# Scale slots first: the setup, the first mixer and two places of the routed mixture rewritten in a two-model decoder

## The chip, the cores and the metric

The kernel runs on one core of a Trainium2 chip. The metric is device time in microseconds (us) for one execution of the whole program, as the median of several runs. The engines are named as in the profile: PE (matmul), PEld (its weight loads), DVE (vector), ACT (activation functions), POOL (general), and SP, whose queue issues nearly all transfers. A float32 matmul leaves two records in the trace, so that "x80" in a row of PE stands for 40 matmuls of the program.

## What is computed

A sequence of 256 tokens of width 1024 goes through two layers of one model and then one layer of another, all in float32. The change touches the start of the first model's layers and the route to its mixture of experts.

```python
c_act = jax.nn.silu(c)
for l in range(DEPTH):                                   # DEPTH = 2
    mod = c_act @ ada_w[l] + ada_b[l]                    # 6 x 1024 numbers
    sh_a, sc_a, g_a, sh_f, sc_f, g_f = jnp.split(mod, 6, axis=-1)
    h = modulate(rms_norm(x, attn_norm_g[l]), sh_a, sc_a)   # h * (1 + scale) + shift
    mix = hybrid_mixer(h, positions, w_in[l], ...)
    x = x + g_a[:, None, :] * mix
    h = modulate(rms_norm(x, ffn_norm_g[l]), sh_f, sc_f)
    f = swiglu(...) if l % 2 == 0 else moe_swiglu(...)   # 8 experts, top 2
    x = x + g_f[:, None, :] * f
return rms_norm(x, final_norm_g)

def hybrid_mixer(h, positions, w_in, ...):
    proj = h @ w_in
    c_q, c_kv, k_r, f_q, f_k, f_v, f_logit = jnp.split(proj, cuts, axis=-1)
    q = rms_norm(c_q) @ w_uq;  kv = rms_norm(c_kv) @ w_ukv   # rope on parts of q and on k_r
    ...                                                  # two attentions, joined, @ w_o
```

## The kernel before

Activations stand with channels on the partitions: `k.xT` and `k.hT` are eight tiles of 128 channels by 256 tokens. Weights come in slots of 1 MB (128 x 2048) through a ring of 14 slots in the order of one stream. A slot of a mixer's input weights holds two output tiles of 128 columns for all eight depth tiles, so a tile costs eight matmuls. SP issues the transfers in program order; a slot that is still owned by an earlier reader is waited for.

Each stage is a block of five engine programs written by hand, and the next block starts when all five have ended. The program order of each engine sets all the order there is.

`stage_setup` makes the first 2048 numbers of the first layer's modulation (shift, then scale) on DVE: for each of eight slots two products of 1024 with the activated condition row, summed along the row (`dve_modulation`, one column of `k.mod` per product). Then come the bias and `k.amp` = (1 + scale) x norm gain. Meanwhile ACT squares x, PE sums the squares with a matrix of ones (`norm.bank`), and ACT and DVE make the inverse root in `k.rstd[:, 0]`.

`stage_mixer` runs for both layers (`l`). Its first block makes all projections: `items` lists 30 results, the first four the latents and the rest (query latent in two tiles, key latent, and a mixed tile with forget logits and the shared key part), 4 to 7 the second attention's queries, 8 to 21 queries, keys and values out of the latents, and 22 to 29 more tiles. PE writes them to five banks in turn (`banks`), and an item waits until ACT has copied out the one five before it (`tile_out`). After item 4 come three matmuls that sum the squares of the latents (`latent_sums`, L719); DVE and ACT make the roots from them, and items 8 on wait for the scaled latents (`lat_ready`). DVE also makes the angles of the rotary embedding (`dve_angles`, L951 to L963, with Sin on ACT), the running sum of the forget gate, the rotations of q and k, and in layer 0 the remaining twelve modulation slots (`modulation`, twelve slots in a ring of four, with the condition row loaded again into `ada_c` and put through Silu by ACT, L741).

In layer 1 the latent tiles are "led": `plain` = x times amp is multiplied before the norm is known, DVE scales the tiles by the inverse root from the banks (`led_tiles`), and ACT adds shift times weight as a bias (`led_shift`). In layer 0 that isn't so: DVE scales x to `k.hT` (L506), ACT adds the shift (L512), and PE makes items 0 on from it.

The routed mixture of the second layer (`stage_blocks` with `WideRoute`) finds each token's two experts on PE and DVE, gathers 96 token rows for the first expert in three row blocks of 32 (`pe_gather_rows`, L1693), and DVE transposes them and adds the shift (`dve_turn_gathered`, L1704 and L1714). Then each expert's gate, up and down products follow (`pe_project`, L1735), in which each weight piece is used for the three row blocks. `row_places` (L1951 to L1959) says where each token's row goes for the later experts; POOL scatters the rows by it.

## Time and profile before

| | |
|---|---|
| median of 3 runs | 2322.0 us (2320.07 to 2325.22) |
| the profiled execution | 2323.23 us, its span 2321.4 us |
| PE busy | 2144.6 us, 92% of the span |
| DVE, ACT, POOL busy | 666.9, 312.8, 50.4 us |
| setup | 0 to 34.8 us |
| first mixer, projections | 35.2 to 104.7 us |
| second mixer, projections | 474.0 to 538.9 us |
| route and first expert's gather | 604.7 to 614.8 us |
| HBM | 315 GB/s over the span |

A stage lasts until its last engine has ended, so the engine that ends last in a block, and what it waited for, says what the block is bound by. Busy time of an engine that ends early costs nothing. The clock granted to PE stands in the windows as a share of full speed: 1.00 is 2.4 GHz, 0.50 is 1.2 GHz.

### The profile page before, as it was taken

To read this page: it belongs to the slowest core of one execution; us is meant where nothing else is said; L and a number is where in the kernel's file an instruction comes from. 1 tells how busy PE (TensorE), PEld (TensorE's weight loads), DVE (VectorE), ACT (ScalarE), POOL (GpSimd) and SP (SyncE) were. 2 spreads that over 40 slices of the span, in tenths; PEclk is the share of its full clock that TensorE was granted. 3 is DMA by queue.
4 is the path that set the end of the run, shared out by engine and by line. 5 is a ranking of instruction groups with operands and counts; after the bars stand their busy time and mean duration, and the time that the engine had idled before them with its cause. 6 is when DMAs were issued, how large, how long until landed. Compare 5 with 4: busy or idle time off the path is not lost. (4 is left out here: it accounts for less than half of the span.)

```text
span 2321.4 us, 46153 instructions
## 1 busy us (share of the span) xinstructions
PE 2144.6 (92%) x21220; PEld 1303.6 (56%) x21220; DVE 666.9 (29%) x1376; ACT 312.8 (13%) x700; POOL 50.4 (2%) x51
## 2 busy tenths in 40 slices
PE   6999999989999999999999999999999997777776
PEld 5888888877534444353535343578889862212221
DVE  6863222355410101101101012237644331111110
ACT  2431000144100000000000000232242110000000
POOL 1010000110100000000000000100000000000000
PEclk9999999999999999999999999999999999777777
DMA  9668654701899999999999999643410689999998
GB/s 398 269 254 345 252 205 204 328 20 63 329 415 400 419 399 419 397 420 395 420 388 420 393 420 417 253 156 133 155 59 4 273 354 421 421 421 421 421 421 361
DMA packets 112779, 734.99 MB, mean 317 GB/s; under 512 B 13888, under 2 KB 17376, under 8 KB 37952
## 3 DMA queue, kind: packets, MB, share of 16 engines
q1 hardware_dynamic: 110640, 724.99, 77.1%
q8 instruction: 170, 2.79, 0.5%
q0 software_dynamic: 1152, 4.19, 0.5%
q10 hardware_dynamic: 784, 2.75, 0.3%
q14 instruction: 33, 0.27, 0.0%
HBM read 721.36 MB, written 10.10 MB: 315 GB/s over the span
## 5 line engine op out<-in xcount | busy, mean ns | idle before, releaser
L1735 PE MATMUL bank<-ring,moe_xg 128*32 128x512 f32 (+1 forms) x6144 | 580.1, 539 | 1.8 <-DMA ring<-wide 1.1
L1735 PEld LDWEIGHTS bank<-ring,moe_xg 128*32 128x32 f32 x6144 | 199.0, 110 | 377.7 <-issue 369.4
L1746 PE MATMUL bank<-ring,moe_turned 128*32 128x256 f32 x5376 | 291.5, 379 | 0.0
L1746 PEld LDWEIGHTS bank<-ring,moe_turned 128*32 128x32 f32 x5376 | 174.7, 110 | 117.1 <-issue 3.1
L1228 PE MATMUL bank<-h_chan,ring 128*128 128x256 f32 x832 | 181.8, 379 | 0.3 <-PEq L863 0.3
L1228 PEld LDWEIGHTS bank<-h_chan,ring 128*128 128x128 f32 x832 | 158.0, 190 | 22.1 <-issue 0.7
L1933 DVE TENSOR_TENSOR moe_hidden<-moe_silu,bank 128x512 f32<-128x512 f32 (+1 forms) x48 | 26.9, 617 | 481.8 <-PE bank L1735 481.8
L2255 PE MATMUL bank<-ring,late 128*32 128x512 f32 x648 | 102.7, 740 | 47.3 <-DMA ring<-stream 47.1
L2724 PE MATMUL bank<-h_chan,ring 128*128 128x256 f32 x624 | 137.2, 380 | 0.0
L2724 PEld LDWEIGHTS bank<-h_chan,ring 128*128 128x128 f32 x624 | 118.0, 190 | 18.9 <-issue 3.3
L1212 PE MATMUL bank<-dense_hidden,ring 128*128 128x256 f32 x448 | 98.8, 379 | 0.0
L1212 PEld LDWEIGHTS bank<-dense_hidden,ring 128*128 128x128 f32 x448 | 85.1, 190 | 11.6
L1884 DVE COPY moe_y<-bank 32x256 f32<-32x256 f32 x48 | 20.0, 416 | 248.6 <-PE bank L1746 248.1
L2255 PEld LDWEIGHTS bank<-ring,late 128*32 128x32 f32 x648 | 16.7, 118 | 123.6 <-DMA ring<-stream 96.3
L1792 ACT ACTIVATE moe_silu<-bank 128x512 f32<-128x512 f32 (+1 forms) x48 | 22.6, 545 | 431.6 <-PE bank L1735 431.6
L2255 PE MATMUL bank<-late 128*32 128x512 f32 x320 | 55.4, 785 | 26.9 <-DMA late<-stream 26.9
L333 DVE CUSTOM_DVE_ANT_0 ada_product<-ada_slots,ada_c 128x1024 f32<-128x1024 f32 x56 | 68.5, 1224 | 18.1 <-DMA ada_slots<-stream 16.7
L698 PE MATMUL bank<-h_chan,ring 128*128 128x256 f32 x320 | 72.3, 387 | 0.3 <-PEq L1152 0.3
L2321 DVE TENSOR_TENSOR moe_hidden<-late,bank 128x512 f32<-128x512 f32 x8 | 5.5, 687 | 231.5 <-PE bank L2255 231.5
L2278 PE MATMUL bank<-ring,tab_sb 128*32 128x512 f32 x304 | 50.8, 764 | 22.7 <-DMA ring<-stream 22.7
L698 PEld LDWEIGHTS bank<-h_chan,ring 128*128 128x128 f32 x320 | 62.3, 195 | 10.5 <-issue 1.7
L1875 ACT ACTIVATE moe_y<-bank 32x256 f32<-32x256 f32 x48 | 18.1, 376 | 354.2 <-PE bank L1746 353.8
(491 smaller groups left out, 2048.6 us busy)
## 6 DMA issues: line engine op xcount, KB each, us to landing
ring<-stream SPq DMA_DIRECT2D x240, 1024.0 KB, 20.8
ring<-wide SPq DMA_DIRECT2D x240, 1024.0 KB, 20.2
ring<-wide SPq DMA_DIRECT2D x128, 768.0 KB, 18.8
late<-stream SPq DMA_DIRECT2D x40, 1024.0 KB, 27.0
ada_slots<-stream SPq DMA_DIRECT2D x28, 1024.0 KB, 7.2
last_slots<-stream SPq DMA_DIRECT2D x16, 1024.0 KB, 27.2
spare_slot<-stream SPq DMA_DIRECT2D x9, 1024.0 KB, 27.1
h_chan<-stream SPq DMA_DIRECT2D x8, 1024.0 KB, 27.2
```

Of the source, the lines that this page charges most:

```text
L333: mul = k.nc.vector.tensor_tensor_reduce(product, w[:, i * D:(i + 1) * D], c_row, 1.0, 0.0, ALU.mult, ALU.add, accum_out=k.mod[:, l, at:at ...
L698: mm = nc.tensor.matmul(b[:, 0:T], w[:, t, i * P:(i + 1) * P], k.hT[:, t, :], start=(t == 0), stop=(t == DT - 1))
L1212: mm = nc.tensor.matmul(k.bank[t // 2][:, (t % 2) * T:(t % 2) * T + T], w[:, f, t * P:(t + 1) * P], hidden[:, c % 2, f, :], start=(c == 0 ...
L1228: mm = nc.tensor.matmul(b[:, f * T:(f + 1) * T], w[:, t, f * P:(f + 1) * P], k.hT[:, t, :], start=(t == 0), stop=(t == DT - 1))
L1735: mm = self.k.nc.tensor.matmul(banks[r][i * TILE:(i + 1) * TILE, 0:width], self.m.xg[:, r, t * TILE:(t + 1) * TILE], w[:, i, :], start=(t ...
L1746: mm = self.k.nc.tensor.matmul(self.sum_bank[r][q * TILE:(q + 1) * TILE, :], self.m.turned[:, r, n * TILE:(n + 1) * TILE], w[:, f2, q * T: ...
L1792: k.nc.scalar.activation(m.silu[:, r, 0:self.span[c]], self.gate_bank[r][:, 0:self.span[c]], ACT.Silu)\
L1884: last = self.k.nc.vector.tensor_copy(self.m.y[r * TILE:(r + 1) * TILE, q * T:(q + 1) * T], self.sum_bank[r][q * TILE:(q + 1) * TILE, :])
L1933: v.tensor_tensor(m.hidden[:, r, 0:self.span[c]], m.silu[:, r, 0:self.span[c]], self.up_bank[r][:, 0:self.span[c]], ALU.mult).then_inc(*se ...
L2255: mm = k.nc.tensor.matmul((self.gate_bank if j < self.per_proj else self.up_bank)[own, :], m.xg[:, t, own], w[:, i, e, :], start=(t == 0), ...
L2278: mm = k.nc.tensor.matmul(k.bank[half][own, :], m.turned[:, f, own], w[:, i, e, :], start=(f == 0), stop=(f == 3))
L2724: mm = nc.tensor.matmul(b[:, 0:T], lhsT, rhs, start=(t == 0), stop=(t == DT - 1))
```

## The change

*Order of the slots.* The stream holds the first layer's scale slots ahead of its shift slots. In the setup SP also issues four slots of the mixer's weights, two between the other transfers and two behind the last shift slot; before, two were issued there, behind the router's weights. The table `tab` moves behind x.

*Setup.* When the four scale slots are done, DVE makes the amp and `plain` = x times amp. PE, after 14 filler matmuls on the condition row, makes the four latent tiles from `plain` into banks 1 to 4, with the eight sums of squares between the first tile's matmuls. The shift slots follow on DVE, and a column `pick_rows` is made from the identity.

*First mixer.* Both layers now have four led tiles. In layer 0 the shift's part is made by row sums: PE multiplies the two slots by columns of the shift, spread over 32 columns, in four partition groups (`shift_rows`); DVE copies the 128 x 512 result out, and PE folds the four groups with `pick_rows` into one column per tile (`fold_rows`, after item 4). DVE scales the led tiles, copies the folded shift, and ACT goes on as in layer 1. The latent sums follow item 5 in layer 0. The angles, and modulation slots 0 and 1, move behind the scaling of the latents, the angles for both layers; ACT's two Sins move from after item 1 to after item 9.

*Routed mixture.* The route has 10 filler matmuls where it had 8 and three more ahead of the gather. DVE turns the gathered rows ahead of `row_places`. The first expert runs four weight pieces for row block 0 before it waits for blocks 1 and 2.

```diff
@@ -354,12 +355,12 @@
                                           ALU.add, ALU.mult))
-def stage_setup(k, loads, nxt, side):
+def stage_setup(k, loads, nxt, side, plain, pick_rows):
...
             for j in range(4):
                 loads.load(sp, j)
-            sp.dma_start(k.tab[:, :], k.dram["tab"][:, :]).then_inc(*x_arrived.up(16))
             sp.dma_start(k.xT[:, :, :], k.dram["xT"][:, :, :]).then_inc(*x_arrived.up(16))
-            for j in range(4, loads.n):
+            nxt.load(sp, 0)
+            sp.dma_start(k.tab[:, :], k.dram["tab"][:, :]).then_inc(*small.up(16))
+            loads.load(sp, 4)
+            nxt.load(sp, 1)
+            for j in range(5, loads.n):
                 loads.load(sp, j)
+            for j in (2, 3):
+                nxt.load(sp, j)
             sp.dma_start(k.router["router1"], k.dram["router1"][:, :, :]).then_inc(*k.counter("router_arrived").up(16))
-            nxt.load(sp, 0)
-            nxt.load(sp, 1)
             side.head(sp)
 
         @block.scalar
         def _(act):
...
-            act.wait_ge(*x_arrived.at(32))
+            act.wait_ge(*x_arrived.at(16))
...
+            act.wait_ge(*small.at(48))
             norm.act_root(act)
...
         @block.tensor
         def _(pe):
-            pe.wait_ge(*x_arrived.at(32))
-            for t in range(DT):
+            def sum_of(t):
                 norm.pe_sum(pe, t, norm.bank, t == 0, t == DT - 1)
-            keep_warm(k, k.bank[7], 32)
+
+            pe.wait_ge(*act_step.at(1))
+            loads.ready(pe, 3)
+            for _ in range(14):
+                nc.tensor.matmul(k.bank[7][:, 0:P], c_row[:, 0:P], c_row[:, 0:P], start=True, stop=True)
+            for n, bank in enumerate(MIXER_LEAD(k)):
+                w = slot_tiles(nxt.ready(pe, n // 2))
+                for t in range(DT):
+                    if n == 0:
+                        pe.wait_ge(*plain_ready.at(t + 1))
+                    nc.tensor.matmul(bank[:, 0:T], w[:, t, (n % 2) * P:(n % 2) * P + P], plain[:, t, 0:T],
+                                     start=(t == 0), stop=(t == DT - 1))
+                    if n == 0 and t >= 3:
+                        pe.wait_ge(*small.at(48))
+                        sum_of(t - 3)
+                if n == 0:
+                    for t in range(DT - 3, DT):
+                        sum_of(t)
 
         @block.vector
         def _(dve):
             link = linker(dve, k.counter("dve_step"))
             dve.wait_ge(*act_step.at(1))
-            dve_modulation(k, dve, loads, range(6), 0, c_row, product, link)
+            dve_modulation(k, dve, loads, range(4), 0, c_row, product, link, 4)
+            dve_bias(k, 0, slice(8, 16), link)
+            dve_amp(k, 0, 0, link)
+            dve.wait_ge(*x_arrived.at(16))
+            for t in range(DT):
+                nc.vector.tensor_scalar(plain[:, t, 0:T], k.xT[:, t, :], k.amp[:, 0, 0, t:t + 1], None, ALU.mult)\
+                    .then_inc(*plain_ready.up())
+            dve.wait_ge(*small.at(48))
+            link(nc.vector.tensor_reduce(pick_rows[:, :], k.t("ident").rearrange("p (q e) -> p e q", q=4)[:, 0:1, :],
+                                         AX, ALU.add))
+            dve_modulation(k, dve, loads, range(4, 5), 0, c_row, product, link, -4)
             norm.dve_inverse(dve, link)
-            dve_modulation(k, dve, loads, range(6, ADA_FIRST), 0, c_row, product, link)
-            dve_bias(k, 0, slice(0, 2 * ADA_FIRST), link)
-            dve_amp(k, 0, 0, link)
+            dve_modulation(k, dve, loads, range(5, ADA_FIRST), 0, c_row, product, link, -4)
+            dve_bias(k, 0, slice(0, 8), link)
...
-        LED = 4 if l else 0
+        LED = 4
+        row_sums, fold_bank = k.bank[6], k.bank[7][:, 0:LED]
+        rows_out, fold_done, shift_out = S("rows_out"), S("fold_done"), S("shift_out")
...
                     sp.dma_start(ada_c, k.dram["c_row"].partition_broadcast(P)).then_inc(*S("ada_arrived").up(16))
-                    for j in range(2, 10):
+                    for j in range(4, 10):
                         loads.load(sp, j)
...
                         for t in range(DT):
-                            if n == 0:
+                            if n == LED and not l:
                                 pe.wait_ge(*S("h_ready").at(t + 1))
...
+                def shift_rows():
+
+                    for j in range(2):
+                        w = slot_tiles(loads.ready(pe, j))
+                        for t in range(DT):
+                            q, col = t % QUADS, k.mod[:, l, t:t + 1].broadcast_to([P, TILE])
+                            mm = nc.tensor.matmul(row_sums[q * TILE:(q + 1) * TILE, j * T:(j + 1) * T], col, w[:, t, :],
+                                                  start=(t < QUADS), stop=(t >= QUADS), skip_group_check=True)
+                        mm.then_inc(k.used, 1)
+
+                def fold_rows():
+
+                    pe.wait_ge(*rows_out.at(1))
+                    for n in range(LED):
+                        mm = nc.tensor.matmul(fold_bank[:, n:n + 1], rows[:, n * P:(n + 1) * P], pick_rows[:, :],
+                                              start=True, stop=True)
+                    mm.then_inc(*fold_done.up())
+
                 if not l:
-                    keep_warm(k, k.bank[7], 5)
+                    shift_rows()
                 for n in range(LED, len(items)):
                     if n == 8:
                         pe.wait_ge(*lat_ready.at(2))
                     if n == 16:
                         pe.wait_ge(*lat_ready.at(3))
                     product(n)
-                    if n == 4:
+                    if n == 4 and not l:
+                        fold_rows()
+                    if n == (4 if l else 5):
                         latent_sums()
 
...
                     elif n < LED:
+                        if n == 0 and not l:
+                            act.wait_ge(*shift_out.at(1))
                         own, bias = led_tiles[:, n, :], led_shift[:, n:n + 1]
...
                         a(vf[:, i, half * T:half * T + T], b[:, 0:T], ACT.Copy).then_inc(*tile_out.up())
-                    if n == 1:
+                    if n == 9:
                         act.wait_ge(*S("angle_ready").at(1))
                         a(sin[:, :], sin[:, :], ACT.Sin)
                         a(cos[:, :], cos[:, :], ACT.Sin).then_inc(*S("trig_ready").up())
-                    if n == 5:
+                    if n == (5 if l else 6):
                         act.wait_ge(*lat_var.at(1))
...
 
-                if l:
-                    for n, bank in enumerate(MIXER_LEAD(k)):
+                if not l:
+                    norm.dve_scale(k.hT, k.amp[:, l, 0, :], norm.scaled)
+                    dve.wait_ge(*loads.done(1))
+                    v.tensor_copy(rows, row_sums[:, 0:2 * T]).then_inc(*rows_out.up())
+                for n, bank in enumerate(MIXER_LEAD(k)):
+                    if l:
                         link(v.tensor_copy(led_shift[:, n:n + 1], bank[:, T:T + 1]))
-                        v.tensor_tensor(led_tiles[:, n, :], bank[:, 0:T], k.rstd[:, 0, :], ALU.mult)\
-                            .then_inc(*lead_scaled.up())
-                else:
-                    norm.dve_scale(k.hT, k.amp[:, l, 0, :], norm.scaled)
-                dve.wait_ge(*S("small_arrived").at(16))
-                dve_angles(k, link, cos, sin, scratch[:, 0, :], scratch[:, 1, :], k.t("freq1"))
-                v.tensor_copy(scratch[:, 2, :], cos[:, :]).then_inc(*S("angle_ready").up())
-                modulation(0, 1)
+                    v.tensor_tensor(led_tiles[:, n, :], bank[:, 0:T], k.rstd[:, 0, :], ALU.mult)\
+                        .then_inc(*lead_scaled.up())
+                if not l:
+                    dve.wait_ge(*fold_done.at(1))
+                    v.tensor_copy(led_shift[:, :], fold_bank).then_inc(*shift_out.up())
+
+                def angles():
+                    dve.wait_ge(*S("small_arrived").at(16))
+                    dve_angles(k, link, cos, sin, scratch[:, 0, :], scratch[:, 1, :], k.t("freq1"))
+                    v.tensor_copy(scratch[:, 2, :], cos[:, :]).then_inc(*S("angle_ready").up())
+
...
                                        ALU.mult).then_inc(*lat_ready.up())
+                angles()
+                modulation(0, 1)
                 modulation(2, 3)
...
         mm.then_inc(*self.logits_turned.up())
-        keep_warm(k, k.bank[4], 8)
+        keep_warm(k, k.bank[4], 10)
         pe.wait_ge(*self.chosen_ready.at(1))
...
         pe.wait_ge(*self.tok_ready.at(4))
+        keep_warm(k, self.tok_banks[0][0], 3)
         pe.wait_ge(*k.counter("picks_ready").at(1))
 
...
 
     def pe_project(self, pe, g, first, banks, width, depth=range(DT)):
-        for t in depth:
+        ahead = 0
+        if first == 0 and not self.looped:
+            ahead = 4
+        passes = [(t, [0]) for t in range(ahead)]
+        passes += [(t, range(1, self.blocks) if t < ahead else range(self.blocks)) for t in depth]
+        for n, (t, rows) in enumerate(passes):
             w = self.loads.ready(pe, first + t, g).rearrange("p (i n) -> p i n", i=QUADS)
-            for r in range(self.blocks):
-                if first == 0 and t == 0 and r == 1 and not self.looped:
-                    pe.wait_ge(*self.xg_ready.at(g * 2 + 2))
+            if ahead and n == ahead:
+                pe.wait_ge(*self.xg_ready.at(g * 2 + 2))
+            for r in rows:
                 for i in range(QUADS):
                     mm = self.k.nc.tensor.matmul(banks[r][i * TILE:(i + 1) * TILE, 0:width],
                                                  self.m.xg[:, r, t * TILE:(t + 1) * TILE], w[:, i, :], start=(t == 0),
                                                  stop=(t == DT - 1))
-            mm.then_inc(self.loads.used, 1)
+            if n >= ahead:
+                mm.then_inc(self.loads.used, 1)
 
...
             route.dve(dve, link)
+            main.dve_turn_gathered(dve)
             row_places(k, m, link)
-            main.dve_turn_gathered(dve)
...
-        add(x["ada_w"][l].T.reshape(24, 2, P, D).transpose(0, 2, 1, 3).reshape(24, P, SLOT))
+        ada = x["ada_w"][l].T.reshape(24, 2, P, D).transpose(0, 2, 1, 3).reshape(24, P, SLOT)
+        add(ada[[4, 5, 6, 7, 0, 1, 2, 3] + list(range(8, 24))] if l == 0 else ada)
```

DVE in the first mixer's projections, before: `posi` are the positions, L333 is a modulation slot's product, L817 and L819 scale the latents.

```order
L506 SCALAR_TENSOR_TENSOR h_chan<-x_chan,amp,rstd 128x256 x8
L951 CAST score<-posi 128x256 [waits small_arrived]
...
L804 COPY score<-cos 128x256 [waits dve_step]
L333 ISA pT,mod<-ring,score 128x1024 [waits late_slot_arrived0,act_step]
...
L807 TENSOR_SCALAR score<-pT,vec_sb 8x256 [waits tile_out,late_slots_used]
L812 TENSOR_SCALAR rstd<-bank 128x256 [waits sums_ready]
L814 RECIPROCAL rstd<-rstd 128x512 [waits dve_step]
L819 SCALAR_TENSOR_TENSOR pT<-pT,vec_sb,rstd 128x256
L333 ISA pT,mod<-ring,score 128x1024 [waits late_slot_arrived2]
```

The same engine and place, now: L853 copies the row sums out, L857 scales the led tiles, L861 copies the folded shift.

```order
L536 SCALAR_TENSOR_TENSOR h_chan<-x_chan,amp,rstd 128x256 x8
L853 COPY plain<-bank 128x512 [waits slots_used]
L857 TENSOR_TENSOR pT<-bank,rstd 128x256 x4
L861 COPY sums<-bank 128x4 [waits y_done]
L869 TENSOR_SCALAR score<-pT,vec_sb 8x256 [waits tile_out]
L874 TENSOR_SCALAR rstd<-bank 128x256 [waits sums_ready]
L876 RECIPROCAL rstd<-rstd 128x512 [waits dve_step]
L881 SCALAR_TENSOR_TENSOR pT<-pT,vec_sb,rstd 128x256
L1015 CAST score<-posi 128x256 [waits small_arrived]
...
L866 COPY score<-cos 128x256 [waits dve_step]
L334 ISA pT,mod<-ring,score 128x1024 [waits late_slot_arrived0,act_step]
```

The angles and the first two slots stood ahead of the latents' roots and now stand behind them.

ACT at the same place, before; L741 is the Silu of the condition row, L760 and L761 square and copy the first latent tile.

```order
L512 ACTIVATE h_chan<-h_chan,mod 128x256 [waits scaled] x8
L741 ACT_TABLE_LOAD
L741 ACTIVATE score<-score 128x1024 [waits ada_arrived]
L760 ACTIVATE score<-bank 128x256 [waits tile_done]
L761 ACTIVATE pT<-bank 128x256
L773 ACTIVATE sin<-sin 128x256 [waits angle_ready]
```

And now; L810 and L811 are the led tiles' square and copy.

```order
L542 ACTIVATE h_chan<-h_chan,mod 128x256 [waits scaled] x8
L794 ACT_TABLE_LOAD
L794 ACTIVATE score<-score 128x1024 [waits ada_arrived]
L810 ACTIVATE score<-pT,sums 128x256 [waits max_ready,state_out]
L811 ACTIVATE pT<-pT,sums 128x256
L799 ACTIVATE qm<-bank 128x256 [waits tile_done] x2
L828 ACT_TABLE_LOAD
L828 ACTIVATE sin<-sin 128x256 [waits angle_ready]
```

The Silu keeps its place ahead of the first tile, and the Sins stand among the queries.

SP, before, from the last setup transfers on: the six ring slots behind the router are two of the mixer and four of the late modulation.

```order
L139 DMA ring<-stream 128x2048 x4
L376 DMA router_w<-router 128x256
L139 DMA ring<-stream 128x2048 [waits slots_used] x2
L652 DMA posi<-pos 128x256
L656 DMA score<-c_row 128x1024
L139 DMA ring<-stream 128x2048 [waits slots_used] x6
```

And now, from x on.

```order
L373 DMA x_chan<-xT 128x2048
L375 DMA tab_sb<-tab 128x1028
L139 DMA ring<-stream 128x2048 [waits slots_used]
L139 DMA ring<-stream 128x2048 x3
L139 DMA ring<-stream 128x2048 [waits slots_used] x2
L382 DMA router_w<-router 128x256
L685 DMA posi<-pos 128x256
L689 DMA score<-c_row 128x1024
L139 DMA ring<-stream 128x2048 [waits slots_used] x4
```

Two slots that were issued behind the positions and the condition row are now issued ahead of them.

## Rows read from the trace of the kernel before

**Rows 1.** DMA issues in 0 to 110 us: count, size, us to landing.

```profile
score<-c_row SPq DMA_DIRECT2D x1, 512.0 KB, 11.7
posi<-pos SPq DMA_DIRECT2D x1, 128.0 KB, 10.8
```

**Rows 2.** Windows: stretch, busy (instructions) by engine, granted clock, DMA share, GB/s.

```profile
30.00:35.00 5.00, 2.92 (x27) 2.73 (x25) 4.54 (x10) 0.00 (x0) 0.00 (x0) 1.00 1.01 419
```

**Rows 3.** Timeline, first mixer: start, us, engine, line, operation [idle before, releaser].

```profile
34.55 0.17 DVE L353 SCALAR_TENSOR_TENSOR amp<-mod,vec_sb 128x8 f32<-128x8 f32 x1
35.25 1.35 PE L323 MATMUL bank<-tab_sb 128*128 128x128 f32 x10 [2.32 <-PEq L365]
36.44 17.50 PE L698 MATMUL bank<-h_chan,ring 128*128 128x256 f32 x80
46.06 0.29 DVE L951 CAST score<-posi 128x256 f32<-128x256 int32 x1 [7.53 <-DMA posi<-pos]
47.31 1.06 ACT L741 ACTIVATE score<-score 128x1024 f32<-128x1024 f32 x1 [6.91 <-DMA score<-c_row]
48.27 0.37 ACT L760 ACTIVATE score<-bank 128x256 f32<-128x256 f32 x1
...
55.53 0.34 DVE L807 TENSOR_SCALAR score<-pT,vec_sb 8x256 f32<-8x256 f32 x1
56.56 0.86 DVE L812 TENSOR_SCALAR rstd<-bank 128x256 f32<-128x256 f32 x2
57.46 3.35 DVE L814 RECIPROCAL rstd<-rstd 128x512 f32<-128x512 f32 x1
62.31 0.48 DVE L819 SCALAR_TENSOR_TENSOR pT<-pT,vec_sb,rstd 128x256 f32<-128x256 f32 x1
69.97 0.41 DVE L823 TENSOR_TENSOR score<-score 8x256 f32<-8x256 f32 x1 [2.23 <-ACT score L782]
...
103.64 0.17 DVE L353 SCALAR_TENSOR_TENSOR amp<-mod,vec_sb 128x8 f32<-128x8 f32 x1
104.35 0.38 ACT L770 ACTIVATE vf<-bank 128x256 f32<-128x256 f32 x1 [3.07 <-PE bank L701]
105.04 3.69 PE L993 MATMUL bank<-km,qm 96*128 96x256 f32 x16 [0.73 <-PEq L649]
```

**Rows 4.** Timeline, second mixer: latent sums and what stands around them.

```profile
474.02 3.69 PE L698 MATMUL bank<-h_chan,ring 128*128 128x256 f32 x16 [0.32 <-PEq L1152]
476.39 1.28 ACT L773 ACT_TABLE_LOAD   x1
477.70 1.86 DVE L952 TENSOR_SCALAR score<-score,tab_sb 128x256 f32<-128x256 f32 x1
486.14 1.22 PE L719 MATMUL bank<-score,tab_sb 128*128 128x256 f32 x2 [7.56 <-ACT score L755]
487.15 12.66 PE L698 MATMUL bank<-h_chan,ring 128*128 128x256 f32 x48
499.65 4.48 PE L706 MATMUL bank<-pT,ring 128*128 128x256 f32 x20
```

**Rows 5.** Windows in the first attention, the second mixer and the route.

```profile
110.00:120.00 10.00, 9.18 (x77) 7.42 (x77) 9.67 (x40) 7.74 (x28) 0.00 (x0) 1.00 0.01 2
482.00:484.00 2.00, 0.00 (x0) 0.00 (x0) 1.83 (x6) 0.00 (x0) 0.00 (x0) 0.50 0.08 4
611.00:612.00 1.00, 1.00 (x16) 0.65 (x12) 0.85 (x5) 0.65 (x1) 0.00 (x0) 0.50 0.00 0
```

**Rows 6.** Timeline, routed mixture: the gather and the first expert's first products.

```profile
610.56 4.48 PE L1693 MATMUL bank<-moe_h_tok,moe_pick 128*32 128x256 f32 x48 [0.57 <-DVE moe_pick L1569]
614.84 1.07 PE L1735 MATMUL bank<-ring,moe_xg 128*32 128x512 f32 x8
616.60 19.95 PE L1735 MATMUL bank<-ring,moe_xg 128*32 128x512 f32 x184 [0.69 <-DVE moe_xg L1714]
```

More of the change, by code:

```diff
@@ L229 @@
           "lead_scaled": "state_out", "plain_last": "y_done",
+          "rows_out": "state_done", "fold_done": "y_done", "shift_out": "max_ready",
           "front_out": "mid_out", "x_done": "o_done", "x_out": "o_out"}
@@ L361, in stage_setup @@
     act_step = k.counter("act_step")
-    x_arrived = k.counter("x_arrived")
+    x_arrived, plain_ready = k.counter("x_arrived"), k.counter("plain_ready")
     c_row, product = (k.hT[:, i:i + 4, :].rearrange("p t n -> p (t n)") for i in (0, 4))
@@ L602, with stage_mixer @@
 UQ, UKV = 4, 5
-def stage_mixer(k, l, loads, nxt, norm, nxt_norm, side=None, lead=None, route=None):
+def stage_mixer(k, l, loads, nxt, norm, nxt_norm, side=None, lead=None, route=None, pick_rows=None):
     nc = k.nc
@@ L636, in stage_mixer @@
         ends = [n + 1 == len(items) or items[n + 1][1] != items[n][1] for n in range(len(items))]
-        LED = 4 if l else 0
+        LED = 4
+        row_sums, fold_bank = k.bank[6], k.bank[7][:, 0:LED]
+        rows_out, fold_done, shift_out = S("rows_out"), S("fold_done"), S("shift_out")
+        rows = None if l else lead.plain[:, :, :].rearrange("p t n -> p (t n)")[:, 0:2 * T]
         led_tiles = pT[:, 1, :, :].rearrange("p h n -> p (h n)").rearrange("p (t n) -> p t n", t=4)
@@ L3619, in program @@
         k.router["router1"] = early.enter_context(nc.sbuf_tensor("router1_w", [P, DT, TILE], F32))[:, :, :]
-        stage_setup(k, loads["ada"], after("ada"), late_ada)
+        pick_rows = early.enter_context(nc.sbuf_tensor("pick_rows", [P, 1], F32))
+        stage_setup(k, loads["ada"], after("ada"), late_ada, plain, pick_rows)
         norms = {name: (TokenNorm if name in ("moe1", "moe2") else StreamNorm)(k, k.bank[b]) for name, b in (
@@ L3623, in program @@
         stage_mixer(k, 0, loads["mix0"], after("mix0"), norms["mix0"], norms["dense"], late_ada,
-                    Lead(k, plain, k.amp[:, 0, 1, :], k.mod[:, 0, 24:32]))
+                    Lead(k, plain, k.amp[:, 0, 1, :], k.mod[:, 0, 24:32]), pick_rows=pick_rows)
         mixer_lead = Lead(k, plain, k.amp[:, 1, 0, :], k.mod[:, 1, 0:8])
```

## The prediction

> **What bounds the kernel now.** The page comes first: PE is busy for most of the span, and up to the last mixture PE carries each stage in turn; in that mixture transfers end last. So an edit early in the kernel is worth what it moves the start of the next stage, and the shift reaches the end whole. The timeline, stage by stage, gives it.
>
> First mixer, projections. PE works without a gap from 36.44 us [rows 3]. DVE waits for the positions until 46.06 and ACT for the condition row until 47.31 [rows 3]: both transfers stand behind the slots issued before them, 10.8 and 11.7 us from issue to landing [rows 1], while DMA moves 419 GB/s [rows 2]. DVE then works almost without rest to 103.81, ACT copies the last tile out by 104.73, and attention starts on PE at 105.04 [rows 3]. PE and DVE are both full here, so taking work from PE alone buys nothing.
>
> Second mixer. PE idles 7.56 us before the third latent sum [rows 4]: ACT has stopped at its Sin, for which DVE is still making angles, and the square that PE needs stands behind the Sin. In the gap the granted clock falls to 0.50 [rows 5], the lower of its two levels (1.2 GHz).
>
> Wide mixture. The 24 gather matmuls take 4.48 us, with the granted clock at 0.50 [rows 5, 6], and the second row block of the first expert waits until 616.60 [rows 6].
>
> **Setup and first mixer.** *Setup.* Four 1 MB slots of the mixer, which came last or later, now stand ahead of the other rows, two of them ahead of the last shift slots. Two slots are 2.1 MB, at 419 GB/s 5.0 us [rows 2]. PE has 32 tile and 8 sum matmuls, 17.5 us by the row with 40 of them [rows 3], from about 21.4 (an estimate from the bytes ahead of the first mixer slot), and ends near 39. DVE has three slots left when the norm's root comes near 29, and ends there too, against 34.7 [rows 3]. The mixer starts 4.3 us later with 32 of its matmuls made, 14.0 us of PE's work. The exact start matters little, as the next step shows.
>
> *What ACT waits for.* The positions and the condition row are still issued at the start of the mixer, and two more slots than before now precede them. The condition row lands at 47.3 + 5.0 = 52.3. ACT's first tile stands behind its Silu of that row. The new work ends before it: DVE's scaling, the shift rows, tile 4, the fold and the copy of the shift reach about 46. The sixteen 32-column matmuls of the shift rows are not in this trace; at the price of full ones they take 7.0 us, and with tile 4 (3.5) and four fold matmuls (1.75) they would end at 51.8, so their price is nothing at either end.
>
> *Where PE then waits.* Item 5 writes the bank of led tile 0 and waits for ACT's copy of it: 52.3, 0.96 to the first square [rows 3], two activations: 54.15. PE idles from 46 to 54. In the second mixer an idle of 7.56 us is followed by a sum that takes 1.0 where 0.44 is usual, and by 24 matmuls that take 12.5 where 10.5 is usual [rows 4]: 2.6 us lost at the lower clock. I take the same here. Item 5 and the three sums (3.5 + 1.3 + 2.6) end at 61.55.
>
> *DVE's chain.* Variances 0.9 and reciprocal 3.35 [rows 3] reach 65.8. ACT's root stands behind item 6: PE to 65.05, two copies of 0.38 [rows 3], a table load of 1.28 [rows 4], the root about 0.6 (between 0.37 for 256 elements and 1.06 for 1024 [rows 3]): 67.8. Three scalings of 0.48 end at 69.2, against 62.8 before [rows 3]. Then comes all that used to fill the wait: angles and two modulation slots ran from 46.06 to 55.53, 9.5 us; the rest ran from 62.7 to 103.8 with 2.2 idle [rows 3], 38.9. DVE ends at 117.6, and nothing covers this tail, as PE is through near 108. Attention starts at 117.9 instead of 105.04: **+12.9**. Queued behind DVE's waits are SP's forget rows, the last side slots and the output weights; DVE takes a side slot each 2.5 us, about the pace at which one lands, and the weights have the whole attention.
>
> *Attention's start.* PE has then idled some 9 us and begins its 8 products (3.69 us [rows 3]) at the lower clock. By the second mixer that loses at most 2.6; some of it DVE hides, the fuller engine there (9.67 of 10 us [rows 5]). Between 0 and 2.6 I take **+2.2**, near the measured loss, since DVE's first operation needs these products.
>
> **Second mixer.** Angles now stand behind the latents for both layers. Item 4 (3.5), three sums (1.3) and items 5 to 7 (10.5) follow one another from 474.02 and end at 489.3, where the queries start, against 499.65 [rows 4]: -10.3. DVE's latents must be there by then: its forget operations now run beside POOL's memsets, where a small operation took 1.86 us [rows 4]; with two such the chain ends near 488. The Sin now sits between the queries: a table load of 1.28 [rows 4] and two Sins, of which some 0.45 reaches PE through the banks. Net **-9.85**, within -9 and -10.3.
>
> The Trainium skill, "ScalarE: Activation LUTs", What ACT_TABLE_LOAD costs, puts a switch of tables at about 2.66 us with the drain behind the load. The load here is 1.28 [rows 4]; by the page's figure the whole sum would come out 1.4 us worse, an estimate.
>
> **The two mends.** Filler matmuls are to keep the clock up through the route, and DVE turns the gathered rows before the row places. If the clock holds, the gather takes 2.6 us, from 610.7 to 613.3; block 0 is ready at 612.6, and its four passes, 0.86 each (1.07 with the tail [rows 6]), run to 616.7, by which time block 1 is turned. Before, one pass was done at 616.60: three passes, **-2.45**. If the clock doesn't hold, the gather ends near 615.1, and -0.6 is left. The row places and POOL's scatter come some 4 us later; their first reader is the load of the next expert's rows, queued on SP behind slots that PE frees in seven turns of 2.6 us.
>
> **Sum.** 12.9 + 2.2 - 9.85 - 2.45 = +2.8 us on a span of 2321.4. That execution took 2323.2, 1.2 above the median of 2322.0. On the median this is **2325**.
>
> **Rivals.** *The condition row isn't delayed* and lands at 47.3. All of the first mixer comes 5.0 us earlier, and PE's idle shrinks to 3 us, after which, as after the 2.32 us before 35.25 [rows 3], matmuls would run at full pace: another 2.6. That is 2317, faster. For it: it is half a slot in size and goes to another tile. Against: in this trace it waited its turn [rows 1].
> The Trainium skill, "DMA: Bandwidth & Descriptors", Queues, rings and completion order, says that completion is not first in, first out per issuing engine, though each ring is taken in order. The first half would give this rival, the second the forecast; the landing times here agree with the second.
>
> *The filler doesn't hold the clock* in the route: +1.85, 2327. For it: between the two fillers stand only tiny matmuls still. Against: the stretch without filler is shorter.
>
> *The first attention stays at the lower clock*, the slower side: PE is busy 9.18 of 10 us there, with short gaps [rows 5]. Twenty such us at half rate would cost up to 15, 2340. It decides once the low clock lasts 4 us longer than I took, of which half is lost. Against: in the second mixer the 24 matmuls after the gap lost 2.0 of 10.5 us, so the clock came back within them.
>
> **How the numbers follow.** Forecast 0.50, undelayed row 0.12, clock not held 0.20, cold attention 0.13, something else 0.05. Within 0.2% is about what a measurement of this kernel can't tell from no change: 2317.4 to 2326.6. Faster: the first rival and a little of the rest, 0.12. Slower: cold attention, half of the unheld clock and the upper end of the forecast, 0.35. Same: 0.53. The range runs from the first rival, 2317, to 2331, which takes in the upper ends of attention's start and of the mends; left out is mostly cold attention.
>
> **What would show it.** First mixer: ACT's Silu of the condition row near 52, PE idle before item 5, DVE last with its end near 118, and attention's first products slow. A Silu near 47 is the first rival. Second mixer: no gap at the latent sums, and queries 15.3 us after the stage's first matmul instead of 25.6. Wide mixture: granted clock 1.00 through the gather. A first mixer that isn't some 13 us longer, or a second that isn't 10 shorter, makes the prediction wrong.

## The result

The changed kernel takes 2332.2 us (median) against 2321.8 before, a ratio of 1.0041 with an interval of 1.0030 to 1.0051: slower, by 10.5 us where 2.8 were forecast, and 1.2 us above the upper end of the range. The traces differ by 10.9 us at the start of PE's last group of products. Behind that start the changed trace takes another 1.6 us to its end, 8.3 us against 6.7; all eight traces with the setup turned over take 8.2 to 9.5 there, the five without 6.6 to 6.9, and nothing here shows why. Where the 10.9 us come from, stretch by stretch, by the starts of the groups of matmuls named:

| stretch | before, us | changed, us | difference | forecast |
|---|---|---|---|---|
| span's start to first attention | 105.04 | 118.31 | +13.27 | +12.9 |
| attention, to its output projection | 30.96 | 33.74 | +2.78 | +2.2 |
| second mixer, first matmul to the keys' products | 33.27 | 23.68 | -9.59 | -9.85 |
| route's fillers to the turn behind the first expert's gate products | 30.12 | 27.66 | -2.46 | -2.45 |
| from there to the last expert's down products | 814.80 | 820.53 | **+5.73** | 0 |
| from there to the last mixture's first products | 435.25 | 436.29 | +1.04 | 0 |
| from there to the last products | 428.19 | 428.36 | +0.17 | 0 |

These are the rows of PE behind the table (start, length, line, operation, and the idle time before with what ended it), first those of the kernel before that were not shown:

```profile
136.00 3.69 PE L876 MATMUL bank<-h_chan,ring 128*128 128x256 f32 x16 [0.30 <-PEq L983]
507.29 1.89 PE L708 MATMUL bank<-pT,ring 128*128 128x256 f32 x8
606.36 2.03 PE L323 MATMUL bank<-tab_sb 128*128 128x128 f32 x16
636.48 0.42 PE L1811 MATMUL bank<-tab_sb,moe_pick 128*96 128x128 f32 x2
...
1404.72 2.78 PE L1735 MATMUL bank<-ring,moe_xg 128*32 128x512 f32 x24 [0.98 <-DMA ring<-wide]
1407.67 10.51 PE L1735 MATMUL bank<-ring,moe_xg 128*32 128x512 f32 x96 [0.17 <-DMA ring<-wide]
1451.28 36.44 PE L1746 MATMUL bank<-ring,moe_turned 128*32 128x256 f32 x672
1886.53 1.06 PE L2255 MATMUL bank<-spare_slot,late 128*32 128x512 f32 x8
2314.72 1.99 PE L2294 MATMUL bank<-posi,rstd 128*128 128x256 f32 x8 [0.81 <-DVE rstd L2332]
```

And the timeline of the changed kernel, of PE, and of ACT and DVE in the first mixer:

```profile
42.37 3.72 PE L731 MATMUL bank<-h_chan,ring 128*128 128x256 f32 x16
45.93 0.95 PE L770 MATMUL bank<-pick_rows,plain 128*128 128x1 f32 x8
52.23 1.06 ACT L794 ACTIVATE score<-score 128x1024 f32<-128x1024 f32 x1 [6.59 <-DMA score<-c_row]
54.23 6.02 PE L731 MATMUL bank<-h_chan,ring 128*128 128x256 f32 x14 [7.35 <-ACT pT L811]
69.01 0.48 DVE L881 SCALAR_TENSOR_TENSOR pT<-pT,vec_sb,rstd 128x256 f32<-128x256 f32 x1
...
117.61 0.17 DVE L354 SCALAR_TENSOR_TENSOR amp<-mod,vec_sb 128x8 f32<-128x8 f32 x1
118.31 6.83 PE L1057 MATMUL bank<-km,qm 96*128 96x256 f32 x16 [9.86 <-PEq L682]
152.05 3.69 PE L940 MATMUL bank<-h_chan,ring 128*128 128x256 f32 x16 [0.30 <-PEq L1047]
490.07 3.69 PE L731 MATMUL bank<-h_chan,ring 128*128 128x256 f32 x16 [0.32 <-PEq L1216]
493.60 1.46 PE L752 MATMUL bank<-score,tab_sb 128*128 128x256 f32 x6
505.25 4.48 PE L739 MATMUL bank<-pT,ring 128*128 128x256 f32 x20
513.75 1.89 PE L741 MATMUL bank<-pT,ring 128*128 128x256 f32 x8
612.80 2.48 PE L324 MATMUL bank<-tab_sb 128*128 128x128 f32 x20
617.13 2.80 PE L1758 MATMUL bank<-moe_h_tok,moe_pick 128*32 128x256 f32 x48
619.75 20.78 PE L1805 MATMUL bank<-ring,moe_xg 128*32 128x512 f32 x192
640.46 0.42 PE L1882 MATMUL bank<-tab_sb,moe_pick 128*96 128x128 f32 x2
...
1273.23 1.07 PE L1805 MATMUL bank<-ring,moe_xg 128*32 128x512 f32 x8 [0.57 <-DMA ring<-wide]
1275.70 69.79 PE L1805 MATMUL bank<-ring,moe_xg 128*32 128x512 f32 x744 [1.41 <-DMA ring<-wide]
1384.88 1.06 PE L1805 MATMUL bank<-ring,moe_xg 128*32 128x512 f32 x8 [1.41 <-DMA ring<-wide]
1387.36 40.53 PE L1805 MATMUL bank<-ring,moe_xg 128*32 128x512 f32 x360 [1.42 <-DMA ring<-wide]
1460.99 36.44 PE L1817 MATMUL bank<-ring,moe_turned 128*32 128x256 f32 x672
1897.28 1.07 PE L2326 MATMUL bank<-spare_slot,late 128*32 128x512 f32 x8
2325.64 1.99 PE L2365 MATMUL bank<-posi,rstd 128*128 128x256 f32 x8 [0.81 <-DVE rstd L2403]
```

In the first mixer the places named ahead are all there: the Silu at 52.23, PE's idle 7.35 us before item 5, DVE last with its end at 117.8, attention's first products slow, 6.83 us where [rows 3] have 3.69. In the second mixer the three sums run as one group, and the queries start 15.2 us after the first matmul. The route hands the first expert over 2.46 us sooner, as forecast. What was not forecast lies behind that: PE waits 4.8 us for slots in the last two experts, where before it waited 1.15. That is 3.7 of the 5.73 us. Behind the last of these waits the granted clock is 0.50 from 1388 to 1390 us, 0.80 and 0.74 in the stretches beside that and 1.00 again from 1392; this slows PE by 1.7 us at most, an estimate from 3.4 us at half speed.

The cause was sought where the eight experts' slots start to flow. POOL's scatter of the rows, the first of four issues before and now:

```profile
613.46 1.19 POOL L2016 DMA_INDIRECT rows<-moe_h_tok,moe_row_int  x1 [12.31 <-DVE moe_row_int L1959]
```
```profile
624.22 1.19 POOL L2087 DMA_INDIRECT rows<-moe_h_tok,moe_row_int  x1 [16.63 <-DVE moe_row_int L2030]
```

The windows (columns as in [rows 2]; the last three are granted clock, DMA share, GB/s), of the kernel before and of the changed one:

```profile
612.00:614.00 2.00, 2.00 (x24) 1.25 (x20) 1.26 (x6) 0.00 (x0) 0.54 (x1) 0.50 0.00 0
614.00:616.00 2.00, 1.90 (x24) 0.74 (x16) 0.86 (x2) 0.00 (x0) 1.61 (x2) 0.91 0.40 156
616.00:618.00 2.00, 1.40 (x16) 0.51 (x20) 1.76 (x9) 0.00 (x0) 1.47 (x2) 1.00 0.91 369
```
```profile
618.00:620.00 2.00, 2.00 (x40) 1.17 (x36) 0.88 (x2) 0.09 (x1) 0.00 (x0) 1.00 0.00 0
620.00:624.00 4.00, 4.00 (x40) 1.17 (x36) 3.52 (x16) 0.00 (x0) 0.00 (x0) 1.00 0.02 4
626.00:628.00 2.00, 2.00 (x24) 0.61 (x20) 0.00 (x0) 0.00 (x0) 1.64 (x2) 1.00 0.98 223
```

Before, the scatter had DMA to itself from 613.5 us until the first freed slot was asked for at 618.58. Now DMA stands idle from 614 to 625, the first slot is asked for at 625.14, and the scatter runs beside the slots: its four issues land after 10.5 us (median) instead of 4.2. Counted from the start of the route's fillers, the scatter starts after 11.4 us instead of 7.1, while the first slot is asked for after 12.3 us, where it was 12.2: the passes ahead over the first row block give no slot back. SP, in its turn, stands for it at the head of its queue, which the DMA queue's waits show:

```profile
SPq L1985 <- DMA rows<-moe_h_tok,moe_row_int: 8.7, 1, 8.7
```

### The profile page after: what moved, and what is told of

Read it like the earlier page. It is cut to its first block and busy times, and to the rows that moved or that the text cites. A ratio compares the mean times of both kernels' runs of the same rounds, so it can differ in the third digit from the quotient of the medians.

```text
span 2333.9 us, 46193 instructions
## 1 busy us (share of the span) xinstructions
PE 2149.9 (92%) x21224; PEld 1309.6 (56%) x21224; DVE 671.9 (29%) x1392; ACT 313.6 (13%) x700; POOL 50.3 (2%) x51
## 5 line engine op out<-in xcount | busy, mean ns | idle before, releaser
L1292 PE MATMUL bank<-h_chan,ring 128*128 128x256 f32 x832 | 181.8, 379 | 0.3 <-PEq L927 0.3
L1292 PEld LDWEIGHTS bank<-h_chan,ring 128*128 128x128 f32 x832 | 158.0, 190 | 22.1 <-issue 0.7
L2795 PE MATMUL bank<-h_chan,ring 128*128 128x256 f32 x624 | 137.2, 380 | 0.0
L2795 PEld LDWEIGHTS bank<-h_chan,ring 128*128 128x128 f32 x624 | 118.0, 190 | 18.9 <-issue 3.3
L731 PE MATMUL bank<-h_chan,ring 128*128 128x256 f32 x256 | 59.4, 393 | 7.7 <-ACT pT L811 7.4
L731 PEld LDWEIGHTS bank<-h_chan,ring 128*128 128x128 f32 x256 | 50.4, 198 | 16.6 <-issue 9.5
```

The source lines that it names most:

```text
L731: mm = nc.tensor.matmul(b[:, 0:T], w[:, t, i * P:(i + 1) * P], k.hT[:, t, :], start=(t == 0), stop=(t == DT - 1))
L1292: mm = nc.tensor.matmul(b[:, f * T:(f + 1) * T], w[:, t, f * P:(f + 1) * P], k.hT[:, t, :], start=(t == 0), stop=(t == DT - 1))
L2795: mm = nc.tensor.matmul(b[:, 0:T], lhsT, rhs, start=(t == 0), stop=(t == DT - 1))
```

## The experiments

Three theories for the 5.73 us. **A:** the scatter's transfers, 2.1 MB, moved out of idle DMA time into a stream that leaves no room for them. **B:** the four passes ahead, made for every expert, ask for slots before they land: all of PE's waits lie among those passes. **C:** SP's wait of 8.7 us delays the slots. Each run stands against the kernel before on the same chip.

| run | time, us | before, us | ratio (interval) |
|---|---|---|---|
| e1_places_first | 2329.7 | 2324.6 | 1.0023 (1.0013 to 1.0032) |
| e2_ahead_once | 2334.1 | 2324.6 | 1.0046 (1.0029 to 1.0063) |
| e6_rows_later | 2332.8 | 2322.3 | 1.0042 (1.0028 to 1.0056) |
| e7_places_last | 2324.6 | 2322.3 | 1.0008 (0.9999 to 1.0018) |
| e4_row_early | 2325.9 | 2324.6 | 1.0008 (0.9999 to 1.0018) |
| e5_warm_tail | 2332.2 | 2324.6 | 1.0038 (1.0024 to 1.0052) |
| f1_two_parts | 2312.5 | 2322.3 | 0.9957 (0.9943 to 0.9971) |
| f1_again | 2313.1 | 2322.4 | 0.9948 (0.9928 to 0.9968) |
| f3_no_fillers | 2312.7 | 2322.4 | 0.9947 (0.9927 to 0.9967) |
| f2_all_mended | 2317.2 | 2322.3 | 0.9979 (0.9969 to 0.9988) |
| f4_slots_in_turn | 2317.6 | 2322.4 | 0.9976 (0.9966 to 0.9987) |

**Row places first.**

```diff
-            main.dve_turn_gathered(dve)
             row_places(k, m, link)
+            main.dve_turn_gathered(dve)
```

> The changed kernel with the row places ahead of the turn again, as before; fillers and the four passes ahead stay. In the changed kernel the last expert's down products start at 1460.99 us, 9.71 later than before, though the first expert's gate products were only 3.98 later; 5.7 us went in between. Theory A, the scatter's transfers: POOL's four scatters of 2.1 MB ran before in a stretch in which DMA had nothing else, now (624 to 629 us) beside the ring's slots, and the stream that feeds the wide mixture is later by their time. Then the scatters move some 4 us forward here, the down products start near 1457.7 (1451.28 and the 6.44 by which the route is late), and the time falls by about 3.3 us. Theory B, the passes ahead ask for four slots of every expert earlier than they land: nothing changes, 1461. Theory C, SP stands 8.7 us at the head of its queue for the scatter and that alone delays the slots: all 5.7 us come back, 1455.3.

The time is 5.1 us above before, where the changed kernel is 10.5. Route to down products takes 843.86 us, 4.3 less than in the changed kernel and 3.35 less than the mean of 847.2 of the three traces with this place as the change has it (848.19, 846.72, 846.71). By the traces that is A's size (3.3 us) rather than C's (5.7). The times alone would speak for C, as they fall by 5.3 us, but each stands against other runs of the kernel before; the run with the next rows later decides.

**Four passes ahead for the first expert only.**

```diff
-            ahead = 4
+            ahead = 1 if g else 4
```

> The changed kernel with four passes ahead for the first expert only, and one for the seven others, as before; the row places stay behind the turn. PE's waits of 0.57, 1.41, 1.41 and 1.42 us for slots all lie among those passes, at the starts of the seventh and eighth expert. Theory B, the passes ahead cause them: they go, the last down products start near 1457.5, and the time falls by 3 to 3.5 us. Theory A, the stream itself is late by the scatter's transfers: the waits move to later slots of the eighth expert, where PE waited before the change too, the down products still start within 0.7 us of 1461.0, and the time stays.

The stretch takes 847.44 us, as in the three traces above, and the time stays 9.5 us above before. The waits still add up to 4.7 us, and most of them move to later slots of the eighth expert, as A has it (one of 0.64 us now stands ahead of down products):

```profile
1343.48 36.47 PE L1817 MATMUL bank<-ring,moe_turned 128*32 128x256 f32 x672 [0.64 <-DMA ring<-wide]
```

B falls: where PE waits is only where a late stream is noticed first.

**The next rows loaded six slots later.**

```diff
-                    if j == 20 and g + 1 < G:
+                    if j == 26 and g + 1 < G:
```

> The changed kernel with the loads of the next expert's rows six slots later in SP's order (ahead of slot 26 of an expert, not 20), so that SP no longer stands for the scatter. The measure is the stretch from the fillers of the route to the last expert's down products: 844.92 us before, 848.19 changed, 843.86 with the row places first, 846.7 in the two runs that change nothing here. Theory A, the scatter's transfers take their time out of the stream wherever SP stands: the stretch stays within 846 to 848.5, and the time stays. Theory C, SP's wait of 8.7 us is what delays the slots: the stretch falls to 844 or less, as with the row places first, and the time by 3 us.

SP no longer waits for the scatter at all, and the stretch is 848.49 us, the time 10.4 us above before. C falls.

**The kernel before with the row places last.** The first edit turned round, alone, in the kernel before.

> The kernel before with one edit: the row places behind the turn of the gathered rows, as the change has them; no fillers, no passes ahead. Theory A: the scatters start some 4 to 6 us later and fall beside the ring's slots; the stretch from the route's fillers to the last down products grows from 844.92 by 2 to 3.5 us, and so does the time. Rival: what the change lost in the wide mixture came from its other parts there (fillers, passes ahead), and the order of these two alone costs nothing: 844.9.

The time rises by 2.2 us, with an interval that still includes no change. The gather happened to run at full clock here, 2.80 us instead of 4.48, so the stretch from the fillers grew by 0.7 only; counted from the first expert's first product, it grew from 836.44 to 838.79, by 2.35. That measure sorts all traces. From the first expert's first product to the last down products, with the row places first: before 836.4, e1 836.8, f1 835.3, f1 again 835.7, f2 836.0, f3 836.9, f4 835.4. Last: changed 841.2, e2 840.5, e4 839.8, e5 839.8, e6 841.6, e7 838.8. The two groups don't meet, and their means lie 4.2 us apart. Matched by what else they have from the route on, the traces give 2.4 us (before and e7), 3.5 (e1 against the changed kernel, e4 and e5) and 4.8 (f2 and f4 against e2). So the place of the row places costs 2.4 to 4.8 us of the stream, wherever SP or PE then stand. That it does so by the scatter's transfers is what B and C leave, and what the windows show; no run moves the scatter alone. The size fits: 2.1 MB at the 419 GB/s of [rows 2] take 5.0 us, an estimate.

The Trainium skill, "DMA: Bandwidth & Descriptors", Queues, rings and completion order, says that a DMA engine takes turns between the queue rows that have work. The landing times agree: the same four scatters took 4.2 us (median) with DMA mostly to themselves and 10.5 beside SP's slots.

**The condition row ahead of the late slots.**

```diff
-            side.head(sp)
...
                     sp.dma_start(ada_c, k.dram["c_row"].partition_broadcast(P)).then_inc(*S("ada_arrived").up(16))
+                    side.head(sp)
                     for j in range(4, 10):
```

> The changed kernel with the first four late modulation slots issued behind the positions and the condition row instead of ahead of them. Theory of the prediction: ACT's Silu, which stood until 52.23 us for that row, is what keeps PE idle for 7.35 us before item 5, and DVE's chain and the end of the block hang on it. The row then lands near 45, the Silu is over before the folded shift is there (47.1), PE's gap shrinks to 1 to 1.5 us and its restart is at full clock, DVE ends near 109 instead of 117.8, and attention starts near 109.6 instead of 118.31: 8.7 us less. Rival: with the slots issued later DVE waits for them, and what the start gains is lost before the end: attention after 115.

The Silu is over at 46.3, PE's gap is 1.35 us instead of 7.35, and attention starts at 110.77, 7.54 us sooner. What is missing of the expected 8.7 fits the restart, which was slow even so: item 5 took 5.38 us for 3.7. The time falls from 10.5 to 1.3 us above before.

```profile
45.23 1.06 ACT L794 ACTIVATE score<-score 128x1024 f32<-128x1024 f32 x1
47.78 5.38 PE L731 MATMUL bank<-h_chan,ring 128*128 128x256 f32 x16 [1.35 <-ACT pT L811]
110.77 6.72 PE L1057 MATMUL bank<-km,qm 96*128 96x256 f32 x16 [9.84 <-PEq L681]
```

**Fillers ahead of the first attention.**

```diff
                     if n == (4 if l else 5):
                         latent_sums()
+                if not l:
+                    keep_warm(k, k.bank[7], 34)
```

> The changed kernel with 34 filler matmuls (some 9.2 us at 0.27 each) behind PE's last projection of the first mixer, in which PE otherwise waits 9.86 us for DVE. Theory: attention lost 2.78 us because its first products ran at the lower clock (6.83 us instead of 3.69). With the filler the eight products take 3.7 us, and the output projection starts 33.7 us after the products instead of 31.0 before the change and 33.74 in the changed kernel, that is 31.0 again: 2.8 us less. Rival: DVE, the fuller engine there, hid most of the slow products, or another cause (its own start, the table load of ACT at 118.27) took the time: less than 1 us comes back.

```profile
117.09 3.69 PE L1059 MATMUL bank<-km,qm 96*128 96x256 f32 x16 [2.25 <-PEq L682]
151.56 3.62 PE L947 MATMUL bank<-score,tab_sb 128*128 128x256 f32 x16
```

From the products to the squares of the output (line 947) it is 34.47 us, as before (34.49), against 37.27 in the changed kernel: 2.80 us back, all that attention had lost. The time follows, 7.7 us above before.

**Two parts of the change alone.** The kernel before with the angles moved in the second layer only (and ACT's Sins there), and the route's mends with the row places first and the four passes ahead for the first expert only. Here are the edits in the mixer; those in the route are left out.

```diff
-                    if n == 1:
+                    if n == (9 if l else 1):
...
+                if not l:
+                    angles()
                 modulation(0, 1)
...
+                if l:
+                    angles()
                 modulation(2, 3)
```

> The kernel before with two parts of the change alone: the angles behind the latents and the Sins behind item 9 in the second layer only, and the route's fillers with four passes ahead for the first expert, the row places staying first. Setup and first mixer are as before. By the traces the second mixer gives 9.6 us (queries' last products 23.7 us after the stage's first matmul instead of 33.3) and the route 1.1 us: 10.7 us faster than before. Rival: transfers bind the last mixture, and the start gained is lost to waits for them: less than half of it arrives.

2312.5 us, 9.8 faster than before: it beats both kernels. The second mixer takes 23.68 us, and from the fillers to the last down products it is 842.42, 2.5 less than before: the mends' forecast, once the scatter stays where it was. With four passes ahead for every expert, in e1, only 1.1 of it was left.

> The kernel with two parts of the change alone, once more, beside the two others on the same chip: 2312.5 us, 9.8 below the kernel before; gather 2.80 us.

2313.1 us, 9.4 faster, with 842.81 us in that stretch.

**The same without new fillers.**

> The kernel with two parts of the change alone, without its new fillers in the route (8 as before, none ahead of the gather). The gather took 4.48 us in the kernel before, at a granted clock of 0.50, and 2.80 in every kernel with the fillers, but 2.80 too in the one that only put the row places last, without fillers. If the fillers hold the clock, the gather takes 4.48 here and the time is 1 to 2 us longer than with them. If the clock there differs from execution to execution whatever stands ahead, or hangs on something else, the gather may take 2.80 here, and the two times agree.

The gather took 4.47 us, and the stretch 845.39, 2.6 to 3.0 more than with fillers; yet the median is the same, 2312.7. With fillers the gather took 2.80 in all ten traces; without, 4.48, 4.47 and 2.80. That the fillers hold the clock is likely; that the time gains by it isn't shown. No run has the angles alone, so what the route's mends add to the time isn't shown either: the 9.6 us of the second mixer are as much as the whole gain.

**Everything put right.** Row early, angles and one modulation slot in DVE's waits, 8 fillers ahead of attention, row places first, passes ahead once.

```diff
+                if not l:
+                    angles()
                 dve.wait_ge(*tile_out.at(4))
...
+                if not l:
+                    modulation(0)
                 dve.wait_ge(*lat_sum.at(1))
```

> The changed kernel with what the runs so far blame put right: the condition row ahead of the late slots, the angles and one modulation slot in DVE's two waits of the first mixer (3.0 and 3.7 us), 8 filler matmuls ahead of the first attention, the row places first, four passes ahead for the first expert only. Attention started at 110.77 with the row early; angles 4.4 and a slot 2.5 hidden give near 104, against 105.04 before; with the second mixer (9.6) and the route (1.1) it is some 11.8 us faster than before. Rival: angles ahead of the forget logits push the latents' roots back, and the setup turned over is worth nothing or costs some us: then it stands no better than the kernel with two parts alone.

Attention starts at 105.57, 0.3 us later than in the kernel with two parts, with its first products at 6.46 us; DVE had waited 2.81 for a slot:

```profile
72.48 1.23 DVE L334 CUSTOM_DVE_ANT_0 pT<-ring,score 128x1024 f32<-128x1024 f32 x1 [2.81 <-DMA ring<-stream]
```

In the next try the late slots 4 to 7 go ahead of the mixer's last two, with 12 fillers:

> The changed kernel with everything put right, once more, with two edits in the first mixer: the late slots 4 to 7 are issued ahead of the mixer's last two weight slots (DVE waited 2.81 us for slot 4 with the first try, attention at 105.57), and 12 filler matmuls instead of 8 ahead of attention, whose first products still ran at the lower clock (6.46 us). If these two are what is left, attention starts near 102.8 with products of 3.7 us, 2.4 us ahead of the kernel with two parts alone, and the time is about 2 us below that one's. Rival: DVE bounds the block whatever comes first, and the setup turned over gives nothing: attention at 104.5 or later, and no better time.

```profile
83.17 1.22 DVE L334 CUSTOM_DVE_ANT_0 pT<-ring,score 128x1024 f32<-128x1024 f32 x1 [2.71 <-DMA ring<-stream]
106.05 6.94 PE L1066 MATMUL bank<-km,qm 96*128 96x256 f32 x16 [2.92 <-PEq L681]
```

DVE's wait has not gone but moved, to a later slot, 2.71 us at 83.17, and attention starts no sooner: item 5 restarted slowly again (5.38 us), and DVE, which starts the block 4 us later than before, ends at 105.5. DVE still ends this block, and in these two tries the 32 matmuls made ahead of it give nothing. The rival isn't settled, though: without the wait for a slot DVE would end near 102.8, an estimate, which is where the expectation had attention start. By the medians both tries lose some 4.6 us to the kernel with two parts. By the start of the last products it is 2.0 and 1.3, as attention starts later and at the lower clock; 2.8 and 1.6 more lie behind that start, where the spans of the two tries end 9.4 and 8.2 us later and those of the kernel with two parts 6.6.

## Why the prediction was wrong

**Setup and first mixer: right, and for the reasons given.** The condition row's Silu started at 52.23 (52.3 forecast), item 5 at 54.23 (54.15), DVE's latents were scaled at 69.5 (69.2), DVE ended at 117.8 (117.6). The run with the row early shows that ACT's wait for it was the cause. The first rival, a row that isn't delayed, didn't come. The third, a first attention that stays at the lower clock, didn't either: only its first products were slow.

**Attention's start: right in kind, +2.78 for +2.2.** The products lost 3.14 us (6.83 for 3.69), more than the 2.6 given as the most, and DVE hid little of it. The run with fillers gives 2.80 back.

**Second mixer: right, -9.59 for -9.85.** The queries start 10.45 us sooner, and the Sin among them costs 0.86 instead of 0.45. The Trainium skill's "ScalarE: Activation LUTs", What ACT_TABLE_LOAD costs, would, by the prediction's estimate, have had the sum 1.4 us worse than forecast; in the trace the load takes 1.28 us as before, and this term is 0.3 worse.

**The two mends: here it failed.** "The row places and POOL's scatter come some 4 us later; their first reader is the load of the next expert's rows", queued behind slots: that put the delay at nothing. I had looked for who waits for the scatter and not for what it runs beside. Even the reader named there waited for it, 8.7 us, which by the run with the rows later cost nothing. What cost was the stream: 5.73 us were lost behind the first expert, and the term of -2.45 came out at +3.27. The runs that change the row places' order put 2.4 to 4.8 us of it down to that; the rest isn't assigned. What hid the scatter before, idle DMA ahead of the first freed slot, was to be seen in the windows of before. The local gain of -2.46 is right in sum by some luck: the first expert's products started 1.53 us sooner, where 1.85 were forecast from the clock, and the passes ahead gave 0.93 where 0.6 were. The granted clock was 1.00 through the gather, as forecast. The signs that would show the prediction wrong lay in the two mixers and the gather, and all came out right; none looked at the stream behind them.

**The opening shares in it.** "up to the last mixture PE carries each stage in turn" leaves DMA out of the wide mixture: PE is busy throughout, but DMA's share stands at 1.01 there too, and PE waited for slots at 1404.72 and 1407.67, 1.15 us in all. A gain ahead of it could still reach the stage's end, as 2.5 and 2.1 us do in the two traces of the kernel with two parts; but a transfer added to the full stream had nothing left to hide behind.

The rest, +1.04 us, is the last mixture's gather, 5.44 us instead of 3.81, less 0.6 between the models; without this and the mends' miss the traces would differ by 4.2 us, within the range.

## What to carry to other kernels

Where one engine and DMA are both full for a long stage, cost each edit on both: a transfer that moved from DMA's idle time into its full time cost here, by the matched traces, 2.4 to 4.8 us of its whole length of 5.0, although no engine lost time by waiting for it. Moving an engine's work out of a block helps only if that engine ends the block; here DVE did, and the kernel with the two small parts, which took waits out of PE's path, is the fastest of all.

## What the hardware showed beside this

Sixteen matmuls of 32 columns (the shift rows) took 1.93 us, far under the 7.0 of the prediction's price for full ones. After the 2.84 us of fillers in f4 an idle of 2.92 us was followed by products of 6.94 us, at a granted clock of 0.50; after the 7.75 us of fillers in e5 an idle of 2.25 us was followed by products of 3.69. The last mixture's gather took 5.44 us in four traces of the thirteen and 3.81 in nine, with the same wait of 0.56 us ahead; in the changed kernel the granted clock from 1890 to 1900 us was 0.83, against 1.00 from 1880 to 1890 in the kernel before, and what decides it stays open.
